# A gated mixer layer on eight cores: the adaLN modulation moved ahead of the transposes, its shift added by GpSimd, and the first weights cast on chip

## The chip, the cores and the metric

The kernel runs on the 8 NeuronCores of one Trainium2 chip. Each core computes one element of the batch and no core waits for another. A core has five engines with an instruction queue each: TensorE (PE in the profile; its weight loads are PEld), VectorE (DVE), ScalarE (ACT), GpSimd (POOL) and SyncE (SP, which here only issues DMAs). Instructions of one queue run in order; between queues they wait on semaphores. The metric is the device time of the slowest core in microseconds (us): 686.18 us, the median of 3 runs (685.82 to 687.73).

## What is computed

Cut to what matters (one layer, D = 1024, 2048 latent tokens and 256 context tokens per batch element):

```
shift, scale, gate = split(silu(c) @ ada_w + ada_b)      # once with c, once with c_ctx
hn = rmsnorm(h, norm_g) * (1 + scale) + shift            # x with c's row, ctx with c_ctx's
z  = hn @ w_in                                           # for ctx only the first 1024 columns
xa, ga, u, v, gb = split(z)                              # 1024 columns each
lru  = rg_lru_both_directions(short_conv(xa)) * silu(ga) # each scan starts from ctx's final state
sgu  = gelu(u) * mix_chunks_of_128(layernorm(gelu(v))) * silu(gb)
out  = rmsnorm(x + gate * (concat(lru, sgu) @ w_out), final_g)
```

The change is about the first three lines and the v columns of the fourth.

## The kernel before

The input is cut into 18 tiles of 128 tokens: 2 of context, then 16 of x, taken in pairs. The kernel has four stretches.

The head loads and prepares. GpSimd's queue issues the shift and scale columns of `ada_w` and the v columns of `w_in` as DMAs that write bf16 (L247, L248). SyncE issues the small parameters and the tiles (`xin`, six buffers, L197). ScalarE sums the squares of a tile (L400), VectorE scales the sum (L565), GpSimd takes the power -0.5 (L309), and VectorE multiplies the tile by it into `xs`, f32 (L572). TensorE multiplies `ada_w` with the two condition columns, 128 small matmuls (L810); the result has the feature on the partition.

The V stage follows. For a pair, TensorE transposes the two tiles in f32 (L799); ScalarE (L409) and VectorE (L579) read the transposed features out of PSUM, four chunks of 128 x 256 each, and apply scale and shift there as per-partition scalars, writing `xmT` in bf16. TensorE multiplies the pair with the v weights (L721), ScalarE applies the gelu (L330), VectorE takes mean and variance (L550, L552, L554), GpSimd the power -0.5 (L314), and VectorE normalises into `V` (L560). Inside this stage the first convolution of the recurrent group is made (L322, L481), and at its end the gate row `gx` (L839, L650). The table of what each engine does in pair `g` is written out by hand in `dve_program`, `act_program`, `pool_program` and `pe_program`; the context is pair 0 and is done in the head.

The main loop over 8 heads `h` (about 51 to 54 us each) makes gates, scans, `ga`, `u`, `gb` and the chunk mix. The tail makes the output projection and the last normalisation. PSUM is handed out by a list `fill` that names, for each of four pairs of banks, its uses in order; each use waits for the one before it (`pe_free`).

The lines that set the order around the change are TensorE's. `d_wv` is the landing of the v weights:

```
            e.wait_ge(d_wv, 16)
            for g in range(1, 9):
                if g <= 7:
                    pe_tr(e, g + 1)
                pe_v(e, 2 * g - 2)
                pe_v(e, 2 * g - 1)
```

## Time and profile before

| what | value |
|---|---|
| time, median of 3 runs | 686.18 us (685.82 to 687.73) |
| the profiled execution: first to last instruction of its slowest core (core 1) | 682.4 us |
| the same, the 8 cores | 674.5 to 682.4 us |
| busy: PE, DVE, ACT, POOL | 507.6 us (74%), 474.0 us (69%), 385.2 us (56%), 72.1 us (11%) |
| first matmul with the v weights (L721) | 67.30 us |
| end of the last normalisation into `V` (L560) | 149.84 + 0.81 = 150.65 us |
| first gate activation of the main loop (L368) | 154.89 us |

The profile gives no time of its own for the profiled execution beyond the span of 682.4 us; the median of the runs is 3.8 us longer than that span, for what lies around the first and the last instruction. "Busy" is what an engine's instructions took; a busy share is a mean over stretches with different limits, so the stretch that a change touches has to be read by itself. The chain of waits goes back from the last instruction to what released it, step by step.

### The profile page before, as it was taken

The numbers are of one execution on the slowest core, as the hardware profiler recorded it, in microseconds if no ns is written. First come the engines' busy times: TensorE is split into PE (matmuls) and PEld (weight loads), VectorE is DVE, ScalarE is ACT, GpSimd is POOL, SyncE is SP. The second block draws the span as 40 slices with busy tenths as digits, with TensorE's granted clock in tenths as the row PEclk, the third lists the DMA queues.
The fourth block names the chain that finished last, engine by engine and source line by source line (L and its number), as shares of the span: only waits on it lengthen the run. The fifth ranks groups of instructions, "written<-read, shape, count | busy, mean of one in ns | idle before, by whom it ended". The sixth has DMA issues, their size and how long they took to land.

```text
span 682.4 us, 7518 instructions; the slowest of 8 cores (674.5 to 682.4 us)
## 1 busy us (share of the span) xinstructions
PE 507.6 (74%) x2498; PEld 241.1 (35%) x2498; DVE 474.0 (69%) x449; ACT 385.2 (56%) x382; POOL 72.1 (11%) x108
## 2 busy tenths in 40 slices
PE   1223999998947948957967866966966944999994
PEld 0122545543513513523523422422422411444441
DVE  1112799870589789589689689689689686476555
ACT  2214666437777777786785895795795760122111
POOL 3002133121100110000000000000000000010000
PEclk9996999999979978878877979879879885999998
DMA  8999973024232219313311412312200296167432
GB/s 148 184 208 257 203 177 32 0 39 45 18 30 22 50 17 153 56 16 30 56 15 17 69 16 27 59 15 28 50 1 0 81 226 188 53 225 215 155 116 100
DMA packets 55014, 57.98 MB, mean 85 GB/s; under 512 B 40128, under 2 KB 40128, under 8 KB 54976
## 3 DMA queue, kind: packets, MB, share of 16 engines
q0 software_dynamic: 43888, 22.29, 27.5%
q1 hardware_dynamic: 11088, 35.21, 15.2%
q8 instruction: 21, 0.34, 0.2%
q14 instruction: 17, 0.14, 0.1%
HBM read 67.71 MB, written 12.06 MB: 117 GB/s over the span
## 4 chain that ended last, share of the span: by engine, by line
PE 43%; DVE 19%; issue 12%; ACT 11%; DMA 11%; another core or an unknown queue 2%; DVEq 0%; ACTq 0%; POOL 0%; POOLq 0%
PE ps L786 14%; PE ps L742 13%; PE ps L721 7%; DVE xc L481 6%; DMA adaW<-ada_w 6%; DVE ti L494 5%; DMA xmT<-w_out 5%; PE ps L772 4%; ACT ti L368 3%; DVE ps L536 3%; ACT tr L368 2%; ACT sp L347 2%; PE ps L799 2%; DVE ti L500 2%
## 5 line engine op out<-in xcount | busy, mean ns | idle before, releaser
L742 PE MATMUL ps<-xmT,wr 128*128 128x512 bf16 x768 | 205.9, 427 | 45.6 <-DVE xc L481 38.8
L742 PEld LDWEIGHTS ps<-xmT,wr 128*128 128x128 bf16 x768 | 81.1, 107 | 160.2 <-issue 92.3
L481 DVE SCALAR_TENSOR_TENSOR xc<-ps,par,xc 128x770 f32<-128x770 f32 x72 | 72.8, 1019 | 21.0 <-ACT xc L322 15.6
L772 PE MATMUL ps<-xcb,wg 128*128 128x512 bf16 (+1 forms) x160 | 43.6, 372 | 46.1 <-DVE xcb L488 24.4
L368 ACT ACTIVATE tr<-ps,der 128x1024 f32<-128x1024 f32 (+1 forms) x48 | 41.1, 899 | 47.8 <-DVE ti L500 38.7
L731 PE MATMUL ps<-xmT,wr 128*128 128x388 bf16 x384 | 64.9, 327 | 0.0
L531 DVE TENSOR_TENSOR gub<-gub,sp 128x1024 f32<-128x1024 f32 x16 | 19.6, 1226 | 62.9 <-ACT sp L347 62.9
L786 PE MATMUL ps<-W,V 128*128 128x512 bf16 x256 | 59.3, 379 | 0.2 <-DVE tr L688 0.2
L240 POOL DMA_DIRECT2D wr<-w_in x32 | 28.2, 881 | 294.6 <-PE ps L742 247.1
L721 PE MATMUL ps<-W,xmT 128*128 128x512 bf16 x256 | 57.7, 384 | 1.1 <-DVE Bt L588 0.7
L786 PE MATMUL ps<-xmT 128*128 128x512 bf16 x160 | 41.9, 394 | 19.0 <-DMA xmT<-w_out 19.0
L368 ACT ACTIVATE ti<-ps,der 128x1024 f32<-128x1024 f32 (+1 forms) x48 | 40.7, 900 | 14.4 <-PE ps L772 14.4
L731 PEld LDWEIGHTS ps<-xmT,wr 128*128 128x128 bf16 x384 | 37.1, 97 | 25.2
L799 PE MATMUL ps<-ystg,xs 128*128 128x128 f32 x144 | 22.5, 322 | 31.5 <-DVE xs L572 17.0
L471 ACT ACTIVATE gub<-tr 128x1024 f32<-128x1024 f32 x8 | 8.5, 1057 | 64.4 <-DVE tr L691 64.4
L500 DVE TENSOR_TENSOR ti<-ti,tr 128x2307 f32<-128x2307 f32 x16 | 40.3, 2552 | 2.6 <-ACT tr L393 2.6
L772 PEld LDWEIGHTS ps<-xcb,wg 128*128 128x128 bf16 x160 | 14.3, 99 | 73.8 <-issue 64.4
L494 DVE SCALAR_TENSOR_TENSOR ti<-ti,xc 128x2307 f32<-128x2307 f32 x16 | 40.2, 2555 | 0.0
L688 DVE TENSOR_TENSOR tr<-ps,wr 128x1024 f32<-128x1024 f32 x16 | 19.6, 1222 | 28.3 <-PE ps L786 28.3
L386 ACT ACTIVATE tr<-tr,der 128x2307 f32<-128x2307 f32 x16 | 37.0, 2311 | 1.5
L378 ACT ACTIVATE a<-tr,der 128x2307 f32<-128x2307 f32 x16 | 36.9, 2304 | 0.1
L514 DVE TENSOR_TENSOR_SCAN ti<-a,ti 128x2048 f32<-128x2048 f32 x8 | 35.9, 4485 | 0.9
(90 smaller groups left out, 687.0 us busy)
## 6 DMA issues: line engine op xcount, KB each, us to landing
xin<-x SPq DMA_DIRECT2D x16, 512.0 KB, 11.6
wr<-w_in POOLq DMA_DIRECT2D x32, 256.0 KB, 4.5
out<-tr SPq DMA_DIRECT2D x16, 512.0 KB, 3.0
adaW<-ada_w POOLq DMA_DIRECT2D x3, 2048.0 KB, 36.4
gub<-x SPq DMA_DIRECT2D x8, 512.0 KB, 4.7
a<-x SPq DMA_DIRECT2D x8, 512.0 KB, 5.0
yspill<-ystg SPq DMA_DIRECT2D x6, 512.0 KB, 2.6
xmT<-yspill SPq DMA_DIRECT2D x5, 512.0 KB, 15.1
```

Of the source, the lines that this page charges most:

```text
L368: e.activation(out=dst[:, c0:c1], in_=pslice(fpair("g", h, j), c1 - c0), func=AF.Tanh, scale=0.5, bias=der[:, hbo + col:hbo + col + 1]).th ...
L378: e.activation(out=a[:, 0:NV], in_=tr[:, 0:NV], func=AF.Exp, scale=der[:, Q_CH + col:Q_CH + col + 1], bias=der[:, Q_CH + col:Q_CH + col + ...
L386: e.activation(out=tr[:, 0:NV], in_=tr[:, 0:NV], func=AF.Exp, scale=der[:, Q_CL + col:Q_CL + col + 1], bias=der[:, Q_CL + col:Q_CL + col + ...
L481: e.scalar_tensor_tensor(out=xcp, in0=src[:, :, tp:tp + 385], scalar=par[:, P_CW + h * 4 + tp:P_CW + h * 4 + tp + 1], in1=xcp, op0=ALU.mul ...
L494: e.scalar_tensor_tensor(out=ti[:, 0:NV], in0=ti[:, 0:NV], scalar=1.0, in1=xc[:, 0:NV], op0=ALU.add, op1=ALU.mult).then_inc(v_w)
L500: e.tensor_tensor(out=ti[:, 0:NV], in0=ti[:, 0:NV], in1=trs[s % 2][:, 0:NV], op=ALU.mult).then_inc(v_u)
L721: i = e.matmul(pslice(c + hf * 512, 512), lhsT=xmT[:, k * XP + o:k * XP + o + 128], rhs=W16[:, k * 1024 + hf * 512:k * 1024 + (hf + 1) * 5 ...
L731: m = e.matmul(pslice(c + b * 512, 388), lhsT=wr[:, k * 128:(k + 1) * 128], rhs=xmT[:, k * XP + o:k * XP + o + 388], start=(k == 0), stop= ...
L742: m = e.matmul(pslice(c + b * 512, 512), lhsT=wr[:, slot * 1024 + k * 128:slot * 1024 + (k + 1) * 128], rhs=xmT[:, k * XP + o:k * XP + o + ...
L772: m = e.matmul(pslice(c + q0 - c0, q1 - q0), lhsT=wg2[:, wo:wo + 128], rhs=xcb[:, q0:q1], start=True, stop=True)
L786: m = e.matmul(pslice(opair(tg) + hf * 512, 512), lhsT=lt, rhs=wobs[kc // 8][:, o:o + 512], start=(first and kc == kcs[0]), stop=(last and ...
L799: i = e.transpose(out=pslice(c0, 128), in_=xs[:, b3 * D + k * 128:b3 * D + (k + 1) * 128], identity=ident)
```

## The change

The scale and shift are no longer applied behind the transposes, on partitions, but ahead of them, along a row.

- Head: `ada_w`'s 2048 columns are loaded by SyncE's queue in 8 blocks of 128 rows, in f32 (1 MB each), into four staging buffers that lie in `V`. ScalarE and VectorE cast half a block each to bf16 (`act_cast` L489, `dve_program` L711). TensorE multiplies each block with the condition spread over 128 columns, 8 matmuls of 512 columns a block (L954), so that scale and shift stand on every partition as a row of 1024 features; the bias comes in by a matmul with ones (L944). The v weights come the same way in four blocks of 1 MB, j = 8 to 11, and are cast by ScalarE (`act_wcast` L495) and VectorE (`dve_wcast` L685).
- VectorE makes the product rows `gmx` and `gmc` from the scale and a replicated `norm_g` (L715, L721); ScalarE copies the shift rows out of PSUM (L508, L510).
- `dve_xs` (L673) multiplies a tile by its norm and by the product row in one instruction; GpSimd's new `pool_xm` (L383) adds the shift row and writes bf16. TensorE transposes bf16 (L933), and ScalarE (L481) and VectorE (L679) copy one tile each out of PSUM, with one instruction of 128 x 1024.
- The context becomes the fifth of nine slots (`CSLOT` = 4) instead of the first pair. TensorE takes the halves of the first two v tiles in another order, so that the first half of the weights is used first.
- The gate row `gx` moves from the end of the V stage into the first round of the main loop: its weights are loaded after the V stage (L346), the 16 matmuls (L882) stand between the second and third part of `xa` of head 1, and VectorE's add (L782) behind `dve_fin` of head 0, ahead of `dve_w`.
- The exponential and logarithm of the recurrence's parameter move from the head to the end of the V stage on ScalarE, and the four small scalings that follow them on VectorE.

The core of the diff:

```
         def pool_program(e):
-            for sl in range(2):
-                e.dma_start(out=k3(adaW[:], 2048)[:, :, sl * 1024:(sl + 1) * 1024], in_=adawv[:, :, sl * 1024:(sl + 1) * 1024]).then_inc(d_ada[sl], 16)
-            e.dma_start(out=k3(W16[:], 1024), in_=winv[:, :, 3072:4096]).then_inc(d_wv, 16)
...
+        def pool_xm(e, t):
+            e.wait_ge(v_xs, t + 1)
+            e.wait_ge(a_sh, 2 if t // 2 == CSLOT else 1)
+            if t >= 4:
+                e.wait_ge(p_tr, t - 3)
+            e.tensor_tensor(out=xmb[:, (t % 4) * D:(t % 4 + 1) * D], in0=pr[:, (t % 3) * D:(t % 3 + 1) * D],
+                            in1=shc if t // 2 == CSLOT else shx[:], op=ALU.add).then_inc(g_xm)
...
+        def stage_in(e, j):
+            dst = adst[j % 4]
+            if j >= 4:
+                e.wait_ge(a_cast, j - 3)
+                e.wait_ge(v_cast, j - 3)
+            if j < 8:
+                e.dma_start(out=dst, in_=adaw_d[j * 128:(j + 1) * 128, 0:2 * D]).then_inc(d_stg[j % 4], 16)
+            else:
+                hf, kk = (j - 8) // 2, (j - 8) % 2
+                e.dma_start(out=k3(dst, 512), in_=winv[:, 4 * kk:4 * kk + 4, 3072 + hf * 512:3584 + hf * 512]).then_inc(d_stg[j % 4], 16)
...
+            for j in range(7):
+                stage_in(e, j)
+                if j == 1:
+                    e.dma_start(out=ngrep[:], in_=ngrep_d[:, :]).then_inc(d_ngr, 16)
+            tile_in(e, 0)
+            stage_in(e, 7)
+            tile_in(e, 1)
+            stage_in(e, 8)
+            stage_in(e, 9)
+            tile_in(e, 2)
+            stage_in(e, 10)
+            tile_in(e, 3)
+            stage_in(e, 11)
...
-            e.tensor_scalar(out=xs[:, b3 * D:(b3 + 1) * D], in0=xin[:, b6 * D:(b6 + 1) * D], scalar1=stat[:, 48 + t:49 + t], scalar2=None, op0=ALU.mult).then_inc(v_xs)
+            e.scalar_tensor_tensor(out=pr[:, b3 * D:(b3 + 1) * D], in0=xin[:, b6 * D:(b6 + 1) * D], scalar=stat[:, 48 + t:49 + t],
+                                   in1=gmc if t // 2 == CSLOT else gmx[:], op0=ALU.mult, op1=ALU.mult).then_inc(v_xs)
...
-            for k in range(4, 8):
-                e.tensor_scalar(out=xmT[:, k * XP + o0:k * XP + o0 + 256], in0=pslice(k * 256, 256), scalar1=der[:, gmo + k:gmo + k + 1],
-                                scalar2=der[:, sho + k:sho + k + 1], op0=ALU.mult, op1=ALU.add).then_inc(v_xm)
+            e.tensor_copy(out=k3(xmT[:], XP)[:, :, o0:o0 + 128], in_=k3(tps(s_)[:, D:2 * D], 128)).then_inc(v_xm)
...
+                if s_ <= 6:
+                    pool_xm(e, 2 * s_ + 4)
+                    pool_xm(e, 2 * s_ + 5)
...
+                    if h == 0:
+                        pe_gx(e)
```

Three places in the instruction order carry the argument. The first is GpSimd in one slot of the V stage. `st` is the normalisation's statistics, `ystg` here the root mean squares. Before:

```order
L309 TENSOR_TENSOR ystg<-ystg,der 128x1 [waits v_ms] x2
L314 TENSOR_TENSOR st<-st,der 128x1 [waits v_ve] x2
L309 TENSOR_TENSOR ystg<-ystg,der 128x1 [waits v_ms] x2
L314 TENSOR_TENSOR st<-st,der 128x1 [waits v_ve]
L243 DMA wg<-wg 128x4x128 x2
```

And now:

```order
L376 TENSOR_TENSOR ystg<-ystg,der 128x1 [waits v_ms] x2
L389 TENSOR_TENSOR st<-st,der 128x1 [waits v_ve]
L383 TENSOR_TENSOR xmb<-pr,shx 128x1024 [waits v_xs,a_sh,p_tr] x2
L389 TENSOR_TENSOR st<-st,der 128x1 [waits v_ve]
L376 TENSOR_TENSOR ystg<-ystg,der 128x1 [waits v_ms] x2
```

Two additions of 128 x 1024 now stand in GpSimd's queue between the powers, and the power of the pair's first tile stands behind them.

The second place is VectorE in the head, from the product row to the tiles of slot 1; `pr` holds first the cast blocks, then the products, and `W<-V` are the casts of the v weights. Before, the same stretch was:

```order
L579 TENSOR_SCALAR xmT<-ps,der 128x256 [waits v_gm,p_tr]
L579 TENSOR_SCALAR xmT<-ps,der 128x256 x3
L565 TENSOR_SCALAR ystg<-ystg 128x1 [waits a_ssq] x2
L579 TENSOR_SCALAR xmT<-ps,der 128x256 [waits p_tr]
L579 TENSOR_SCALAR xmT<-ps,der 128x256 x3
L572 TENSOR_SCALAR xs<-xin,ystg 128x1024 [waits g_rstd,p_tr] x2
```

And now:

```order
L721 TENSOR_TENSOR gub<-ps,sp 128x1024 [waits p_mod]
L685 CAST W<-V 128x4x512 [waits d_stg1,p_mod]
L662 TENSOR_SCALAR ystg<-ystg 128x1 [waits a_ssq]
L673 SCALAR_TENSOR_TENSOR pr<-xin,ystg,gmx 128x1024 [waits g_rstd]
L685 CAST W<-V 128x4x512 [waits d_stg3,p_mod]
L679 COPY xmT<-ps 128x8x128 [waits p_tr]
L662 TENSOR_SCALAR ystg<-ystg 128x1 [waits a_ssq]
L673 SCALAR_TENSOR_TENSOR pr<-xin,ystg,gmx 128x1024 [waits g_rstd,g_xm]
```

The copy of the first pair and the products of the fourth tile stand behind the cast of the last block of the v weights (`d_stg3`).

The third place is VectorE in the first round of the main loop, behind the second half of the chunk mix. Before:

```order
L536 SCALAR_TENSOR_TENSOR ps<-ps,par,Bt 128x1024 [waits p_mix]
L543 TENSOR_TENSOR V<-ps,gub 128x1024 [waits v_mx,v_gg]
L494 SCALAR_TENSOR_TENSOR ti<-ti,xc 128x2307 [waits a_gate,v_cv] x2
L481 SCALAR_TENSOR_TENSOR xc<-ps,par,xc 128x770 [waits a_tap]
L481 SCALAR_TENSOR_TENSOR xc<-ps,par,xc 128x770 [waits v_cv] x2
```

And now:

```order
L633 SCALAR_TENSOR_TENSOR ps<-ps,par,Bt 128x1024 [waits p_mix]
L640 TENSOR_TENSOR V<-ps,gub 128x1024 [waits v_mx,v_gg]
L782 TENSOR_TENSOR ti<-ps,ti 128x1024 [waits p_gx,d_bg]
L591 SCALAR_TENSOR_TENSOR ti<-ti,xc 128x2307 [waits a_gate,v_cv] x2
L578 SCALAR_TENSOR_TENSOR xc<-ps,par,xc 128x770 [waits a_tap]
```

The add of the gate row, which waits for TensorE's 16 matmuls, stands ahead of the two long instructions that open the scans' work.

## Rows read from the trace of the kernel before

**Rows 1.** Busy time of each engine in stretches, the V stage (us; x counts instructions).
```profile
80.00:144.00 64.00, 62.86 (x342) 34.25 (x341) 57.39 (x122) 34.89 (x54) 18.00 (x27) 1.00 0.38 72
```

**Rows 2.** The page's DMA queues: packets, MB, share of 16 engines' span.
```profile
q0 software_dynamic: 43888, 22.29, 27.5%
q1 hardware_dynamic: 11088, 35.21, 15.2%
```

**Rows 3.** The page's DMA issues: count, KB, us from issue to landing.
```profile
par<-cT SPq DMA_DIRECT2D x1, 8.0 KB, 1.6
```

**Rows 4.** Timeline at the start of the V stage: start, us, instruction [idle before].
```profile
63.86 3.65 PE L799 MATMUL ps<-ystg,xs 128*128 128x128 f32 x16 [11.39 <-DMA W<-w_in]
67.30 8.07 PE L721 MATMUL ps<-W,xmT 128*128 128x512 bf16 x32
```

**Rows 5.** Timeline of VectorE in one slot of the V stage.
```profile
85.25 1.29 DVE L550 BATCH_NORM_STATS2 st<-adaW 128x6 f32<-128x512 f32 x2 [0.28 <-ACT adaW L330]
...
87.07 0.81 DVE L560 TENSOR_SCALAR V<-adaW,st 128x1024 bf16<-128x1024 f32 x1
87.80 0.21 DVE L565 TENSOR_SCALAR ystg<-ystg 128x1 f32<-128x1 f32 x2
87.92 1.89 DVE L579 TENSOR_SCALAR xmT<-ps,der 128x256 bf16<-128x256 f32 x4
89.73 1.41 DVE L572 TENSOR_SCALAR xs<-xin,ystg 128x1024 f32<-128x1024 f32 x2
91.05 0.81 DVE L560 TENSOR_SCALAR V<-adaW,st 128x1024 bf16<-128x1024 f32 x1
91.77 0.69 DVE L550 BATCH_NORM_STATS2 st<-adaW 128x6 f32<-128x512 f32 x1
```

**Rows 6.** Timeline of TensorE: the transposes of two pairs that follow each other.
```profile
75.21 1.91 PE L799 MATMUL ps<-ystg,xs 128*128 128x128 f32 x16
...
83.86 1.91 PE L799 MATMUL ps<-ystg,xs 128*128 128x128 f32 x16
```

**Rows 7.** Timeline of GpSimd in the V stage.
```profile
85.11 0.55 POOL L314 TENSOR_TENSOR st<-st,der 128x1 f32<-128x1 f32 x1 [4.45 <-DVE st L554]
...
87.26 1.04 POOL L314 TENSOR_TENSOR st<-st,der 128x1 f32<-128x1 f32 x1
...
105.04 1.81 POOL L240 DMA_DIRECT2D wr<-w_in  x2
```

**Rows 8.** Timeline of VectorE beside the last of those.
```profile
106.17 1.20 DVE L560 TENSOR_SCALAR V<-adaW,st 128x1024 bf16<-128x1024 f32 x1
```

**Rows 9.** GpSimd's groups by shape: count | busy us, mean ns of one | idle before.
```profile
L252 POOL TENSOR_SCALAR_AFFINE_SELECT ystg<-ystg 128x128 f32<-128x128 f32 x1 | 0.3, 292 | 0.2 <-POOL ystg L250 0.2
L250 POOL MEMSET ystg<- 128x128 f32 x1 | 0.3, 253 | 0.0
L36 POOL MEMSET const-float32-0.0<- 128x1 f32 x1 | 0.1, 98 | 0.5 <-issue 0.5
```

**Rows 10.** VectorE's groups by shape.
```profile
L699 DVE SCALAR_TENSOR_TENSOR tr<-tr,st,wr 128x1024 f32<-128x1024 f32 x16 | 20.6, 1284 | 13.1 <-POOL st L305 13.1
L688 DVE TENSOR_TENSOR tr<-ps,wr 128x1024 f32<-128x1024 f32 x16 | 19.6, 1222 | 28.3 <-PE ps L786 28.3
L488 DVE CAST xcb<-xc 128x2307 bf16<-128x2307 f32 x8 | 11.1, 1383 | 1.7 <-DVE xc L481 1.6
```

**Rows 11.** Timeline from the end of the V stage to the first gate.
```profile
149.84 0.81 DVE L560 TENSOR_SCALAR V<-adaW,st 128x1024 bf16<-128x1024 f32 x1
...
151.12 1.28 ACT L353 ACT_TABLE_LOAD   x1 [6.03 <-PE ps L742]
...
154.89 2.12 ACT L368 ACTIVATE tr<-ps,der 128x1024 f32<-128x1024 f32 x2 [1.45 <-PE ps L772]
```

**Rows 12.** The same timeline in the first round of the main loop.
```profile
178.08 8.07 PE L731 MATMUL ps<-xmT,wr 128*128 128x388 bf16 x48
...
185.38 5.02 DVE L494 SCALAR_TENSOR_TENSOR ti<-ti,xc 128x2307 f32<-128x2307 f32 x2
```

More of the change, by code:

```diff
@@ L147, in build_nc, with xpair @@
         GPIECES = ((0, 1024), (1024, 2048), (2048, NV))
+        CSLOT = 4
+        def xpair(slot):
+            return slot if slot < CSLOT else slot - 1
         fill = []
         nf = 0
-        for g in range(1, 9):
-            more = {3: [("bt", 0, 0)], 4: [("xa", 0, 0)], 6: [("xa", 0, 1)], 8: [("xa", 0, 2), ("gx", 0, 0)]}.get(g, [])
-            for x in [("v", 2 * g - 2, 0), ("v", 2 * g - 1, 0)] + more:
+        for s_ in range(9):
+            mine = [] if s_ == CSLOT else [("v", 2 * xpair(s_), 0), ("v", 2 * xpair(s_) + 1, 0)]
+            mine += {2: [("bt", 0, 0)], 5: [("xa", 0, 0)], 7: [("xa", 0, 1)], 8: [("xa", 0, 2)]}.get(s_, [])
+            for x in mine:
@@ L208, in sync_program @@
+            e.dma_start(out=sbrep, in_=sbrep_d[:, :]).then_inc(d_sb, 16)
+            e.dma_start(out=par[:, P_CW:P_CW + 32], in_=cwT_d[:, :]).then_inc(d_conv, 16)
+            e.dma_start(out=par[:, P_CB:P_CB + 8], in_=cbT_d[:, :]).then_inc(d_conv, 16)
+            for t in range(6, 18):
+                tile_in(e, t)
+            e.wait_ge(v_vh, 16)
+            e.dma_start(out=bgrep, in_=bgrep_d[:, :]).then_inc(d_bg, 16)
             e.wait_ge(v_gx, 1)
@@ L335, in act_u @@
                 e.wait_ge(v_bt, 8)
-                e.wait_ge(d_gxs, 16)
             else:
@@ L367, in act_gate @@
                 e.wait_ge(v_y, h - 1)
+            if gate == 1 and q == 0 and h == 1:
+                e.wait_ge(d_gxs, 16)
             e.activation(out=dst[:, c0:c1], in_=pslice(fpair("g", h, j), c1 - c0), func=AF.Tanh, scale=0.5,
@@ new lines, in dve_program @@
+            dve_xs(e, 2)
+            dve_wcast(e, 1, 1)
+            dve_xm(e, 0)
+            dve_ms(e, 3)
+            dve_xs(e, 3)
+            for s_ in range(9):
+                if s_ >= 1 and s_ - 1 != CSLOT:
+                    dve_bn(e, 2 * xpair(s_ - 1) + 1)
+                    dve_vhat(e, 2 * xpair(s_ - 1))
+                if s_ == 3:
+                    dve_bt(e)
+                if s_ == 6:
+                    e.wait_ge(d_conv, 32)
+                    dve_conv(e, 0, 0)
+                if s_ == 8:
+                    dve_conv(e, 0, 1)
+                if s_ <= 6:
+                    dve_ms(e, 2 * s_ + 4)
+                    dve_ms(e, 2 * s_ + 5)
+                if s_ <= 7:
+                    dve_xm(e, s_ + 1)
+                if s_ <= 6:
+                    dve_xs(e, 2 * s_ + 4)
+                    dve_xs(e, 2 * s_ + 5)
+                if s_ >= 1 and s_ - 1 != CSLOT:
+                    dve_vhat(e, 2 * xpair(s_ - 1) + 1)
+                if s_ != CSLOT:
+                    dve_bn(e, 2 * xpair(s_))
@@ L666, in dve_program @@
                 dve_fin(e, h, 1)
+                if h == 0:
+                    e.wait_ge(p_gx, 1)
+                    e.wait_ge(d_bg, 16)
+                    e.tensor_tensor(out=gxt, in0=pslice(fpair("gx", 0, 0), 1024), in1=bgrep, op=ALU.add).then_inc(v_gx)
                 dve_w(e, s)
@@ L752, in pe_ga, with pe_gx @@
             pe_half(e, "ga", h, i, 1, 3, d_rga).then_inc(p_ga)
+        def pe_gx(e):
+            c = pe_free(e, "gx", 0, 0)
+            e.wait_ge(d_adg, 16)
+            for hf in range(2):
+                for k in range(8):
+                    i = e.matmul(pslice(c + hf * 512, 512), lhsT=csb[:, k * 128:(k + 1) * 128], rhs=W16[:, k * 1024 + hf * 512:k * 1024 + (hf + 1) * 512],
+                                 start=(k == 0), stop=(k == 7))
+            i.then_inc(p_gx)
         def pe_mix(e, h, i):
@@ new lines, in pe_program @@
+            e.wait_ge(a_row, 1)
+            for v in range(2):
+                for r in range(4):
+                    c = v * 2048 + r * 512
+                    o = D + r * 512 if r < 2 else (r - 2) * 512
+                    i = e.matmul(pslice(c, 512), lhsT=onesf, rhs=adrow[:, o:o + 512], start=True, stop=False)
+            i.then_inc(p_row)
+            e.wait_ge(v_csb, 16)
+            for k in range(8):
+                e.wait_ge(a_cast, k + 1)
+                e.wait_ge(v_cast, k + 1)
+                for v in range(2):
+                    for r in range(4):
+                        c = v * 2048 + r * 512
+                        o = D + r * 512 if r < 2 else (r - 2) * 512
+                        i = e.matmul(pslice(c, 512), lhsT=(csb, ccb)[v][:, k * 128:(k + 1) * 128],
+                                     rhs=adab[k % 3][:, o:o + 512], start=False, stop=(k == 7))
+                        if k == 7 and r % 2 == 1:
+                            i.then_inc(p_mod)
+                if k < 7:
+                    i.then_inc(p_mk)
```

434 lines of the change are left out of this document (235 added, 199 removed).

## The prediction

> **What bounds the kernel now.** Read the head first, since the change begins there. In the timeline TensorE stands idle for 11.39 us until the v weights have landed, and only then begins the third pair's transposes, at 63.86, and the V stage proper, at 67.30 [rows 4]. All weights there come through GpSimd's software queue. The page's queue lines give its speed: 22.29 MB in 27.5% of 682.4 us is 0.119 MB/us of bf16 written, which is 0.238 MB/us of f32 read; the hardware queue moved 35.21 MB in 15.2%, which is 0.339 MB/us [rows 2]. So the head is bound by loading.
>
> Then read the V stage by the stretch view: of 64 us TensorE is busy for 62.86, VectorE for 57.39, GpSimd for 18.00 [rows 1]. TensorE sets the pace (two pairs' transposes begin 8.65 us apart [rows 6]), but VectorE is close behind it. Its slot, by starts in the timeline: statistics of one tile 1.82 (85.25 to 87.07), normalising 0.72 (91.05 to 91.77), scalings 0.12 (87.80 to 87.92), four copies out of PSUM 1.81 (87.92 to 89.73), two products 1.32 (89.73 to 91.05) [rows 5]. Twice 1.82, twice 0.72, and 0.12, 1.81 and 1.32 are 8.3 us. Whoever adds a microsecond to VectorE's slot lengthens the stage.
>
> Last, read GpSimd beside VectorE, the view that decides. A power takes 0.55 us at 85.11, with VectorE's statistics beside it [rows 7, 5]. The one that starts at 87.26, beside VectorE's normalising at 87.07 for 0.81 [rows 5], takes 1.04: it ends 0.42 after VectorE's instruction has ended. It also goes the other way: beside GpSimd's two DMA issues that end at 106.85 [rows 7], the same normalising takes 1.20 instead of 0.81 [rows 8]. So GpSimd and a VectorE instruction of this kind do not run together; one waits until the other is through. Before, that costs nothing, since GpSimd's instructions are short.
>
> The Trainium skill, "SBUF — State Buffer", section "Who interferes with whom", says that the two share a pair of ports, taken as an exclusive lock for a whole instruction, and that a VectorE instruction with two SBUF inputs also contends with a GpSimd instruction that reads SBUF. The 1.04 us agree with its first half; the second half no run here shows yet. By it the time would be the sum below, 704.5; without its second half it would be the first rival's, 693.
>
> **The head.** Up to the last block of v weights SyncE now issues 8 + 4 blocks of 1.049 MB, one replicated row and four tiles of 0.524 MB: 15.2 MB. At 0.339 MB/us that is 44.8 us; before, 18.4 MB (the three weight loads of 13.1, eight tiles, two rows) landed by about 63.3, 0.29 MB/us with the start in it, which would make 52.4. I take 0.33, near the hardware queue's own row, 46.1 us, and 3.6 us for the first issues and the last landing (1.6 for a small one [rows 3]): 49.7, ends 48 and 54. Casts, matmuls by block and the products of the first tiles lie under this loading.
>
> Behind that landing VectorE's order has the cast (1.383 x 2048/2307 = 1.23 [rows 10]), then the copy, then the scaling that lets GpSimd take the fourth tile's power; GpSimd adds the third tile, VectorE multiplies the fourth, GpSimd adds it, TensorE transposes, and only then come the first v matmuls. Prices. The copy of 128 x 1024 out of PSUM: an instruction that reads as much from there takes 1.22 [rows 10], the same work in four pieces 1.81 and a read from SBUF 0.72 [rows 5]; 1.22, one instruction being nearest, ends 0.72 and 1.81. The product with two SBUF inputs: 1.28, the same form and shape [rows 10]. The addition on GpSimd is not in the trace. From below: a memset grows by (253 - 98)/127 = 1.22 ns an element, 1.35 us for 1024 without reading anything; from above: the select grows by (292 - 98)/127 = 1.53 ns with one source, and if a second costs as much, 3.2 us [rows 9]. I take 2.3, the middle, since the nearest row has one of its two sources. So 1.23 + 1.22 + 0.55 + 2.3 + 1.28 + 2.3, 0.5 for 8 transposes (388 columns take 8.07/48 = 0.168 [rows 12], so 128 columns 0.06) and 0.7 for hand-overs: 10.1. The V stage starts at 59.8 instead of 67.30: **-7.5 us**.
>
> The Trainium skill, "GPSIMD Engine Reference", section "Performance versus the Vector engine", gives 4497 ns for an f32 addition of 2048 and advises VectorE for such work; an estimate from it is 2.25 us for 1024, which would make the sum 704.0.
>
> **The V stage.** On VectorE it lasted from 67.30 to the last normalising's end at 150.65 [rows 4, 11], 83.35 us. Changes:
> - copies: 7 x 1.81 become 8 x 1.22 (the context now falls inside): -2.9;
> - products: 12 x 0.66 become 14 x 1.28: +10.0;
> - three powers (1.65) now stand between a slot's scaling and its additions; the copy covers 1.22, the third holds up the first product: 7 x 0.4 = +2.8;
> - the additions: when the two products are through, GpSimd takes the first addition, and the normalising that follows on VectorE waits for its end. Five of the nine slots have that normalising: 5 x 2.3 = +11.5. The second addition lies beside statistics, which left the power at 85.11 alone [rows 5, 7];
> - behind the context's slot there are no statistics: the copy of the next pair waits for two additions, one normalising and the transposes (2.3 + 0.7 + 2.3 + 0.5 = 5.8), against 3.0 of own work: +2.8.
>
> Together +24.2: a full slot on VectorE becomes 3.64 + 1.44 + 0.12 + 1.22 + 0.4 + 2.56 + 2.3 = 11.7 us. TensorE's, at most the old 8.65 [rows 6], falls under it, so what TensorE saves on transposes is worth nothing. ScalarE copies half as often, off the path. The stage ends at 59.8 + 107.6 = 167.4.
>
> **To the first gate.** Before 154.89 - 150.65 = 4.24, under TensorE's matmuls for `gx` and `ga`. Now these are through, but ScalarE waits for the last normalising and four small scalings (0.5), loads a table (1.28) and makes one half of `ga` (1.06, as each of the two activations at 154.89) [rows 11], 0.1 of hand-over: 2.9. -1.3. The exponential and logarithm lie under the last convolution.
>
> **The first round.** Two thirds of the 48 `xa` matmuls that start at 178.08 take until 183.46; 16 of 512 columns for `gx`, at 0.222 by the same measure, take 3.5; they, the add of 1.22 and hand-overs hold `dve_w` (L494) until 188.3 instead of 185.38 [rows 12, 10]: +2.9. Its weights are loaded 25 us earlier. Nothing else in the loop or the tail changes.
>
> Sum: -7.5 + 24.2 - 1.3 + 2.9 = +18.3. The profiled execution's span of 682.4 becomes 700.7; the median stands 3.8 us above the span, so **704.5 us**.
>
> **Rivals.**
> *Products run beside additions.* If only instructions like the normalising are blocked, an addition starts behind the first product, the waits shrink by 1.3 in five slots, at the context and in the head, and the third power costs nothing: -6.5 - 1.3 - 1.3 - 2.8 = -11.9, **693**. For it: only the normalising is seen to wait. Against it: a product reads SBUF twice.
> *GpSimd is slower.* At 3.2 us for an addition, 0.9 more in five slots, twice at the context and twice in the head: +8.1, **713**. For it: its powers of one element need 0.55.
> *No blocking at all, and a quick copy: faster.* All exclusion in the sum is 11.5 + 2.8 + 2.8 and 1.3 in the head, 18.4: without it the change is worth 704.5 - 18.4 = 686, and where the copy also takes 0.72, 8 x 0.5 less, **682**. It decides from the point where VectorE's waits behind additions sum to less than 18 us minus what the copies save. For it: VectorE's statistics left GpSimd's power at 0.55. Against it: rows 7 and 8.
> *The load is not quicker.* At 0.29 MB/us the last block lands at 54: +4.3, **709**; it lies in the range.
>
> **How the numbers follow.** The forecast has 0.56, of it and the slow load together; products beside additions 0.18; slower additions 0.12; no blocking 0.14, of which 0.08 end more than 0.3% below. A measurement of this kernel can tell about 0.3%, 2.1 us, from no change. So faster 0.08, same 0.06, slower 0.86. The range reaches from 690, under the first rival, to 716, over the second with a late load.
>
> **What would show it.** Right: the last v block lands near 50 us and L844 starts near 60; L383 takes 2 to 2.6 us; L657 behind two L673 starts only when an L383 ends; slots of 11 to 12 us; TensorE idle a third of the V stage; the first gate some 15 us late; 3 us more in the first round, none later. Wrong: slots near 9 us with L657 or L673 inside an L383, or an L844 start before 55.

## The result

The changed kernel takes **709.89 us** (median of 4 runs, 708.55 to 710.23) against 686.12 for the kernel before on the same chip: a ratio of 1.0334, 95% interval 1.0317 to 1.0351, 23.8 us slower. The forecast was 704.5 in a range of 690 to 716. The direction and the main mechanism (additions on GpSimd that shut VectorE out) held. The sum was 5.4 us short, and it is luck that it came out so near: misses of both signs stood in it, and one step of the reasoning on TensorE failed.

The span of the slowest core went from 682.4 to 706.9 us, +24.5 (forecast 700.7); the median stands 3.0 us above that span, not 3.8. By place, from the timelines of that core:

| stretch | forecast | measured |
|---|---|---|
| start to first v matmul | -7.5 | 67.30 to 63.72: -3.6 |
| V stage, to the last normalising's end | +24.2 | 83.35 to 112.25: +28.9 |
| from there to the first gate | -1.3 | 4.24 to 2.77: -1.5 |
| first gate to the first long instruction of the scans | +2.9 | 30.49 to 33.33: +2.8 |
| rest | 0 | 497.0 to 494.8: -2.2 |

The -2.2 of the rest lies within the spread of the eight cores (490.8 to 497.4 before, 490.8 to 494.8 now).

The page of the changed kernel: two DMA queues that answer to [rows 2], then the groups of the addition on GpSimd and of TensorE's transposes (count | busy us, mean ns of one | idle before in all, and by releaser).

```profile
q0 software_dynamic: 40768, 15.99, 21.0%
q1 hardware_dynamic: 14210, 48.31, 20.5%
...
L383 POOL TENSOR_TENSOR xmb<-pr,shx 128x1024 bf16<-128x1024 f32 x16 | 45.3, 2845 | 8.1 <-DVE pr L673 8.1
L933 PE MATMUL ps<-ystg,xmb 128*128 128x128 bf16 x144 | 14.7, 267 | 42.2 <-POOL xmb L383 42.2
```

The software queue moves 6.3 MB less, the hardware queue 13.1 MB more. An addition takes 2.85 us on the mean, waits within it included, and TensorE stood idle for 42.2 us in front of transposes that waited for one. That idle time is new with the change.

The head, in the timeline of all engines (start, us, instruction, idle before and releaser), from the last cast of the v weights to the first v matmul:

```profile
54.15 1.23 DVE L685 CAST W<-V 128x2048 bf16<-128x2048 f32 x1 [4.21 <-DMA V<-w_in]
55.30 0.68 DVE L679 COPY xmT<-ps 128x1024 bf16<-128x1024 bf16 x1
...
56.70 2.34 POOL L383 TENSOR_TENSOR xmb<-pr,shx 128x1024 bf16<-128x1024 f32 x1
...
56.90 3.22 DVE L673 SCALAR_TENSOR_TENSOR pr<-xin,ystg,gmx 128x1024 f32<-128x1024 f32 x1 [0.86 <-POOL ystg L376]
...
60.32 2.34 POOL L383 TENSOR_TENSOR xmb<-pr,shx 128x1024 bf16<-128x1024 f32 x1 [1.28 <-DVE pr L673]
...
63.72 1.06 PE L844 MATMUL ps<-W,xmT 128*128 128x512 bf16 x2
```

Read the product L673: it starts 0.2 us behind an addition and takes 3.22 us instead of 1.24, ending when the addition has ended and its own work is done. So not the normalising alone is shut out by an addition: a product with two SBUF inputs is too.

One full slot of the V stage, to be read beside [rows 5, 7]:

```profile
77.03 0.68 DVE L679 COPY xmT<-ps 128x1024 bf16<-128x1024 bf16 x1
77.54 1.06 POOL L376 TENSOR_TENSOR ystg<-ystg,der 128x1 f32<-128x1 f32 x2 [2.44 <-DVE ystg L662]
78.26 2.48 DVE L673 SCALAR_TENSOR_TENSOR pr<-xin,ystg,gmx 128x1024 f32<-128x1024 f32 x2 [0.55 <-POOL ystg L376]
78.57 1.38 POOL L389 TENSOR_TENSOR st<-st,der 128x1 f32<-128x1 f32 x1
79.92 5.78 POOL L383 TENSOR_TENSOR xmb<-pr,shx 128x1024 bf16<-128x1024 f32 x2
...
80.66 2.84 DVE L657 TENSOR_SCALAR V<-gv,st 128x1024 bf16<-128x1024 f32 x1
...
83.42 1.27 DVE L647 BATCH_NORM_STATS2 st<-gv 128x6 f32<-128x512 f32 x2
...
87.88 0.68 DVE L679 COPY xmT<-ps 128x1024 bf16<-128x1024 bf16 x1
```

Copy to copy it is 10.85 us (forecast 11.7; before 8.65, by the transposes of [rows 6]). The normalising at 80.66 takes 2.84 instead of 0.81, so it waits 2.03; the power at 78.57 takes 1.38 instead of 0.55 beside a product; the statistics at 83.42 run beside an addition at their own length. The Trainium skill, "SBUF — State Buffer", section "Who interferes with whom", says that whoever takes the shared port pair first holds it for its whole instruction, and that a VectorE instruction with two SBUF inputs contends with a GpSimd instruction that reads SBUF; the 3.22, the 2.84 and the 1.38 agree with both halves.

Of the signs that the prediction named, two missed: TensorE stood idle for 22% of the V stage (busy 87.1 of 112.25 us), not a third, and the first gate came 23.9 us late, not some 15.

One thing to know for the experiments: in several of their executions some cores ran rounds of the main loop, well behind the change, at a lower granted clock and longer (in the run with the gate row's later add 0.73 to 0.79 on one core and 0.90 to 0.93 on another, which ended 14 us sooner), so whole times carry that, and what an edit does is read from the stretch that it touches, on all eight cores.

### The profile page after: what moved, and what is told of

It is laid out like the page before. It is cut to its first block, busy times and chain, and to the rows that moved or that the text cites. A ratio compares the mean times of both kernels' runs of the same rounds, so it can differ in the third digit from the quotient of the medians.

```text
span 706.9 us, 7562 instructions; the slowest of 8 cores (701.0 to 706.9 us)
## 1 busy us (share of the span) xinstructions
PE 526.8 (75%) x2450; PEld 239.1 (34%) x2450; DVE 495.1 (70%) x438; ACT 392.1 (55%) x368; POOL 121.9 (17%) x125
## 4 chain that ended last, share of the span: by engine, by line
PE 37%; DVE 20%; issue 14%; ACT 12%; DMA 11%; POOL 4%; SPq 1%; DVEq 1%; ACTq 0%; POOLq 0%
PE ps L918 14%; PE ps L865 12%; DVE xc L578 6%; PE ps L844 5%; DVE ti L591 5%; DMA xmT<-w_out 5%; DMA V<-ada_w 3%; PE ps L904 3%; ACT ti L444 3%; ACT tr L444 2%; POOL xmb L383 2%; DMA V<-w_in 2%; DVE ps L633 2%; DVE ti L597 2%; ACT sp L419 2%
## 5 line engine op out<-in xcount | busy, mean ns | idle before, releaser
L865 PE MATMUL ps<-xmT,wr 128*128 128x512 bf16 x768 | 200.4, 418 | 44.8 <-DVE xc L578 36.4
L865 PEld LDWEIGHTS ps<-xmT,wr 128*128 128x128 bf16 x768 | 79.3, 105 | 155.1 <-issue 84.9
L844 PE MATMUL ps<-W,xmT 128*128 128x512 bf16 x256 | 63.1, 407 | 2.9 <-DVE xc L578 1.9
L383 POOL TENSOR_TENSOR xmb<-pr,shx 128x1024 bf16<-128x1024 f32 x16 | 45.3, 2845 | 8.1 <-DVE pr L673 8.1
L854 PEld LDWEIGHTS ps<-xmT,wr 128*128 128x128 bf16 x384 | 37.0, 97 | 27.2 <-issue 2.1
L933 PE MATMUL ps<-ystg,xmb 128*128 128x128 bf16 x144 | 14.7, 267 | 42.2 <-POOL xmb L383 42.2
L405 ACT ACTIVATE gv<-ps 128x1024 f32<-128x1024 f32 x16 | 16.3, 1025 | 45.2 <-PE ps L844 45.2
L804 DVE TENSOR_TENSOR tr<-ps,wr 128x1024 f32<-128x1024 f32 x16 | 19.5, 1222 | 28.9 <-PE ps L918 28.9
L844 PEld LDWEIGHTS ps<-W,xmT 128*128 128x128 bf16 x256 | 26.1, 104 | 36.8 <-issue 12.4
```

The source lines that it names most:

```text
L383: e.tensor_tensor(out=xmb[:, (t % 4) * D:(t % 4 + 1) * D], in0=pr[:, (t % 3) * D:(t % 3 + 1) * D], in1=shc if t // 2 == CSLOT else shx[:], ...
L844: i = e.matmul(pslice(c + hf * 512, 512), lhsT=xmT[:, k * XP + o:k * XP + o + 128], rhs=W16[:, k * 1024 + hf * 512:k * 1024 + (hf + 1) * 5 ...
L854: m = e.matmul(pslice(c + b * 512, 388), lhsT=wr[:, k * 128:(k + 1) * 128], rhs=xmT[:, k * XP + o:k * XP + o + 388], start=(k == 0), stop= ...
L865: m = e.matmul(pslice(c + b * 512, 512), lhsT=wr[:, slot * 1024 + k * 128:slot * 1024 + (k + 1) * 128], rhs=xmT[:, k * XP + o:k * XP + o + ...
```

## Experiments

Twelve kernels were run. The table has the lowest and highest of the eight cores, in us, from their timelines. The code of the edits is shortened, and rows shown are of a run's slowest core where nothing else is said.

| kernel | first v matmul | V stage | ratio to before (95%) |
|---|---|---|---|
| before | 66.5 to 69.3 | 82.1 to 83.5 | 1 |
| changed | 62.4 to 64.0 | 112.1 to 113.2 | 1.033 (1.032 to 1.035) |
| no addition | 56.1 to 58.3 | 93.8 to 95.2 | 1.018 (1.009 to 1.028) |
| constant written instead | 57.6 to 59.8 | 100.3 to 102.9 | 1.015 (1.010 to 1.020) |
| addition on VectorE | 59.2 to 60.9 | 103.6 to 105.6 | 1.021 (1.017 to 1.025) |
| normalising first | 60.8 to 62.5 | 116.6 to 118.6 | 1.046 (1.044 to 1.047) |
| and powers first | 60.7 to 63.2 | 115.8 to 121.9 | 729 to 733 us, see below |
| TensorE's order | 61.1 to 62.5 | 102.4 to 104.3 | 1.036 (1.032 to 1.039) |
| all three orders | 60.8 to 62.6 | 101.8 to 103.0 | 1.029 (1.022 to 1.035) |
| bias row in bf16 | 61.1 to 63.1 | 112.0 to 117.8 | 1.033 (1.030 to 1.036) |
| gate row's add later | 61.3 to 63.2 | 112.7 to 114.1 | 1.047 (1.042 to 1.052) |
| before, bf16 transposes | 64.3 to 66.1 | 79.2 to 81.0 | 0.993 (0.991 to 0.995) |
| before, hardware-queue loads | 60.6 to 63.8 | 82.1 to 83.0 | 0.991 (0.988 to 0.994) |
| before, both | 57.4 to 60.0 | 81.1 to 83.7 | 0.985 (0.979 to 0.990) |

**What does an addition cost?** First leave it out, then put a write of no use in its place.

```
 dve_xs:  -  out=pr[...]            +  out=xmb[...]          # the product writes the bf16 row
 pool_xm: -  e.tensor_tensor(out=xmb, in0=pr, in1=shx, op=add)
          +  nothing                (first run)
          +  e.memset(pr[:, 0:1840], 0.0).then_inc(g_xm)     (second run)
```

> The shift's addition is left out: VectorE's product writes the bf16 row itself, GpSimd adds nothing, so the output lacks the shift. Theory L (GpSimd's addition and VectorE's SBUF instructions exclude each other): the five normalisings that stood behind the products fall from 2.83 to 0.81 us, the powers beside the products stay stretched, a slot falls from 10.9 to about 8.5 us, the head loses two additions (5 us) and the context slot two (4 to 5 us); with five to seven slots that is 24 us, so about 686 us. Rival Q (no exclusion; the additions only lengthen the row's way through GpSimd's queue): only the head and the context slot gain, 8 us, about 702 us, and the normalising behind the products still takes over 2 us.

> As the run without the addition, but GpSimd writes a constant of 128 x 1840 f32 into an unused tile at the addition's place in its queue, waiting for the product and releasing the transposes as the addition did (the output lacks the shift). By the rows of before such a write takes about 2.3 us, as long as the addition, and reads nothing. Theory L in its wide form (any GpSimd work on SBUF shuts VectorE's out): as the changed kernel, 707 to 711 us, the normalising behind the products at 2.8 us. Theory L in its narrow form (only GpSimd's reading does): the normalising at 0.81 us, and what is left over the run without the addition is the way through the queue in the head and the context slot, 692 to 700 us. Rival Q: as the changed kernel in time, with the normalising stretched by something else than the addition.

Without it the stage is 18.2 us shorter than the changed kernel's (94.5 against 112.7 on the mean of the cores), and the head 6 us: by place the 24 us of theory L, with a slot of 8.49 us. The first gate is back at 152.8 to 155.9, where the kernel before has it (153.1 to 155.9). The whole time is not the 686 us of L: 692.6 and 701.9 us in two executions. In the one profiled, the three cores with a mean clock above 0.9 end at 678.5 to 682.3 us, as before, and the five below it at 683.3 to 700.3. The slot of this run, VectorE only:

```profile
71.86 2.48 DVE L668 SCALAR_TENSOR_TENSOR xmb<-xin,ystg,gmx 128x1024 bf16<-128x1024 f32 x2 [0.20 <-POOL ystg L376]
74.26 0.81 DVE L652 TENSOR_SCALAR V<-gv,st 128x1024 bf16<-128x1024 f32 x1
74.98 1.28 DVE L642 BATCH_NORM_STATS2 st<-gv 128x6 f32<-128x512 f32 x2
```

and the same place with the constant:

```profile
73.19 2.48 DVE L672 SCALAR_TENSOR_TENSOR xmb<-xin,ystg,gmx 128x1024 bf16<-128x1024 f32 x2 [0.20 <-POOL ystg L376]
...
75.59 1.42 DVE L656 TENSOR_SCALAR V<-gv,st 128x1024 bf16<-128x1024 f32 x1
...
74.83 3.75 POOL L383 MEMSET pr<- 128x1840 f32 x2
```

The normalising is 0.81 behind the products without an addition and 1.42 with the constant. So it is shut out even by a GpSimd instruction that only writes: neither form of theory L as I had put it, though the time (692.5 and 697.2 us) lies where the narrow form had it. The products are not: their 2.48 for two stands, though the write begins 0.8 us before they end. As a like-for-like test the run is weaker than meant, since the write took 1.69 us (3.38 for an undisturbed pair) and not the addition's 2.34.

Not all of the stage's growth is the additions': without them it is still 11.8 us longer than before (94.5 against 82.7). An estimate from the rows puts that down to the products (14 x 1.24 - 12 x 0.66 = +9.4), the copies (-7.2) and VectorE's waits for the gelu of v (16.2 against 6.8 us in all); no run takes these apart.

**Does the work or the engine cost?** The addition moves to VectorE, behind the products.

```
 dve: dve_xs(2s+4); dve_xs(2s+5)   +  dve_ad(2s+4); dve_ad(2s+5)   # the same tensor_tensor
```

> The shift's addition moves from GpSimd to VectorE, behind the products. VectorE gets 18 instructions of about 1.25 us. Theory L: it loses five waits of 2.03 us and some of the head's and the context slot's way (2.34 against 1.25 us for each of four additions in line, 4 us), and gains 2.5 us in each of seven slots: +17 - 10 - 4, about 713 us, 708 to 716. Rival Q (no exclusion): no wait goes, only the 4 us of the way: about 723 us.

VectorE has 18 x 1.2 us more to do, and the stage is 8 us shorter than the changed kernel's; the ratio 1.021 is below what both theories allowed (698 us, not 708 to 716 or 723). Its slot was as long as before the move (74.26 to 85.01, 10.75), near what theory L reckons (10.85 - 2.03 + 2.35 = 11.2); what I had reckoned too small is that the row's way (product, addition, transposes) shrinks: in the stage VectorE waits 10.8 us for the gelu of v instead of 19.1, and 1.7 for transposes instead of 7.1, at its start, behind the context's slot and at its end:

```profile
75.15 2.48 DVE L669 SCALAR_TENSOR_TENSOR pr<-xin,ystg,gmx 128x1024 f32<-128x1024 f32 x2 [0.20 <-POOL ystg L377]
77.55 2.35 DVE L677 TENSOR_TENSOR xmb<-pr,shx 128x1024 bf16<-128x1024 f32 x2
79.82 0.81 DVE L653 TENSOR_SCALAR V<-gv,st 128x1024 bf16<-128x1024 f32 x1
```

An addition takes 1.18 us here and 2.34 on GpSimd. The rule of the Trainium skill, "GPSIMD Engine Reference", section "Performance versus the Vector engine", that VectorE is for elementwise work, holds by this run: GpSimd's help cost the stage 8 us more than 14 additions of 1.18 us on VectorE do.

**Is it only the wait?** If the 2.03 us of five normalisings were all, an order without them would give 10 us back.

```
 dve, slot s: -  dve_xs; dve_xs; dve_vhat(odd tile)   +  dve_vhat(odd tile); dve_xs; dve_xs
 pool, slot s (second run only):
   -  rstd; rstd; vrs(odd); xm; xm; vrs(even)   +  vrs(odd); rstd; rstd; xm; vrs(even); xm
```

> VectorE's normalising of the odd tile is issued ahead of the slot's two products instead of behind them; behind the products come then the statistics, which ran beside additions unstretched (1.27 us for two). Theory L: the wait of 2.03 us goes in five slots, so 10 us less, about 700 us. Rival Q, or a stage that is bound by TensorE's and the additions' chain and not by VectorE: within 2 us of the changed kernel, 710 us.

> Built on the run in which VectorE normalises ahead of the products (its stage took 117.7 us, its slot 11.85). In GpSimd's queue the power of the even tile moves from behind both additions to between them, and the power of the odd tile from behind the next two row powers to ahead of them. Nothing is added or left out. Theory C (the slot is a loop through GpSimd's queue: row powers, products, additions, power, normalising, and it was the power in line behind the additions that took the freed wait's place): the waits of 1.55 and 1.2 to 1.5 us in front of the two normalisings go, the slot falls to about 9.5 us, the stage to 101 to 105, the time to 1.018 to 1.025 of the kernel before. Rival X (the additions' 4.7 us a slot are taken from VectorE in whatever order, since its products and normalisings can't run beside them): the slot stays above 10.9 us, the stage above 111, the time at 1.03 or more.

Both expectations fell. With the normalising first the stage grew by 5.0 us, its slot to 11.84. Its rows, VectorE and then GpSimd:

```profile
78.93 0.81 DVE L657 TENSOR_SCALAR V<-gv,st 128x1024 bf16<-128x1024 f32 x1 [1.52 <-POOL st L389]
79.66 2.48 DVE L673 SCALAR_TENSOR_TENSOR pr<-xin,ystg,gmx 128x1024 f32<-128x1024 f32 x2
...
87.26 1.27 DVE L657 TENSOR_SCALAR V<-gv,st 128x1024 bf16<-128x1024 f32 x1 [1.55 <-POOL st L389]
...
81.20 5.44 POOL L383 TENSOR_TENSOR xmb<-pr,shx 128x1024 bf16<-128x1024 f32 x2 [2.38 <-DVE pr L673]
86.60 0.55 POOL L389 TENSOR_TENSOR st<-st,der 128x1 f32<-128x1 f32 x1
```

The wait for the lock is gone, and in its place VectorE waits 1.52 and 1.55 us for powers that stand in GpSimd's queue behind the additions (11.0 us in eight such waits). Moving the powers forward takes those waits away (0.7 us is left), and the next loop closes, in rows of core 1:

```profile
88.30 7.07 PE L844 MATMUL ps<-W,xmT 128*128 128x512 bf16 x32
...
93.19 1.28 DVE L647 BATCH_NORM_STATS2 st<-gv 128x6 f32<-128x512 f32 x2
...
95.97 2.35 POOL L383 TENSOR_TENSOR xmb<-pr,wr 128x1024 bf16<-128x1024 f32 x1
...
98.91 7.07 PE L844 MATMUL ps<-W,xmT 128*128 128x512 bf16 x32
```

Now the second addition stands behind the power, the power behind the statistics, those behind the v matmuls (by way of the gelu), and the next v matmuls in TensorE's queue behind the transposes of that second addition: 10.6 us round. That this order is the cause is argued from the rows here and tested by the next edit. On two cores, at a mean clock of 0.89, the stage took 115.8 and 116.0 us, on the other six, at 0.83 to 0.86, 121.0 to 121.9 (729 to 733 us in all, so no ratio says what the edit alone does). By the stage rival X's number stands, but not its reason, since the named waits did go.

**And TensorE's queue?** The transposes of the next pair move between the two tiles of v matmuls (in the first slot and the context's they stay ahead). Then the three orders together.

```
 pe, slot s: -  pe_tr(s+1); pe_v(n); pe_v(n+1)   +  pe_v(n); pe_tr(s+1); pe_v(n+1)
```

> In TensorE's queue the transposes of the next pair stand between the two tiles of v matmuls of the present pair, instead of ahead of both. In the changed kernel TensorE stood idle for 24.8 us of the V stage in front of transposes that waited for additions, with v matmuls behind them that were ready. Theory T (part of the stage's length is these v matmuls in line behind the additions, above all at its start, behind the context's slot and at its end): the stage falls from 112.5 to 104 to 107 us and the time by 6 to 8 us, to 1.022 to 1.025 of the kernel before. Rival V (the loop of products, additions, power and normalising between VectorE and GpSimd alone sets the stage): the idle time of TensorE moves, the stage stays within 2 us, 1.031 to 1.035.

> The changed kernel with the three orders together: VectorE normalises ahead of the products, GpSimd's powers stand ahead of and between the additions, TensorE's transposes of the next pair stand between the two tiles of v matmuls. Theory C with T: the gains add for the most part, a stage of 96 to 100 us and 1.010 to 1.018 of the kernel before, still slower than it, since two products of 1.24 us with two inputs stand where two scalings of 0.66 stood and the additions are still there. Rival X: the stage stays at the 104 us of the new TensorE order alone or above, 1.022 or more.

Theory T's stage came just below its forecast of 104 to 107, 9.2 us shorter on the mean of the cores. The waits of the stage, in the changed kernel (first two rows; its 22.2 is what the expectation has as 24.8) and with the new order, both on core 1 (us in total, times, longest us):

```profile
PE ps L933 <- POOL xmb L383: 22.2, 9, 6.8
DVE st L647 <- ACT gv L405: 19.1, 7, 5.1
```

```profile
DVE st L647 <- ACT gv L405: 9.3, 3, 5.4
PE ps L933 <- POOL xmb L383: 9.1, 6, 2.6
```

TensorE waits 13 us less for additions and VectorE 10 us less for the gelu of v. The whole time did not follow (1.036, where T had 1.022 to 1.025): four cores, at a mean clock of 0.895 to 0.907, end at 687 to 694 us, the other four, at 0.873 to 0.889, at 700 to 705. Whether that is chance or follows from the edit is open. All three orders bring the slot to 9.7 us (copies at 78.26 and 87.95), near the 9.5 of theory C, but the stage only to 102.4, between the two expectations, with the time on rival X's side. The first slot and the context's, where VectorE waits 5.24 us for transposes, grow by 1.2 and 1.1 us, and in the first three slots the lock is back at the other tile's normalising, 1.80 to 2.07 us instead of 0.81. Beside the other two orders TensorE's is worth some 13 us of stage (from 115.8 and 116.0, on the two cores at 0.89, to 101.8 to 103.0), so the loop of the v matmuls is what bound the run without it.

**The head.** The bias row's eight f32 matmuls took 13.99 us, and the matmuls of the first blocks stood behind them; in bf16 they take 3.57.

```
 act: -  adrow (f32) + 1        +  adrb (bf16) = adrow + 1
 pe:  -  lhsT=onesf, rhs=adrow  +  lhsT=ones_b[0:1, :], rhs=adrb
```

> The bias row of the modulation is cast to bf16 and its eight matmuls by a row of ones run in bf16 instead of f32 (they took 13.99 us in the changed kernel, and the first blocks' matmuls and so the staging buffers stood behind them). Theory H (the load was late because the staging buffers came free late): the last cast of the v weights moves from 54.2 to about 50.5 us, the first v matmul from 63.7 to about 60, the time falls by 3 to 4 us, to 1.028 of the kernel before. Rival D (the queue's own rate sets the landing): the eight matmuls shrink but the last cast stays within 1 us of the other runs of this head (50.6 to 54.2), 1.033 of the kernel before.

Theory H falls, rival D stands: the last cast starts at 51.1 to 53.5 us, as in the other kernels with this head. In the changed kernel the stretches of the head show why (span, PE, PEld, DVE, ACT, POOL busy, clock, share of the DMA engines, GB/s):

```profile
5.00:15.00 10.00, 9.25 (x11) 3.81 (x12) 3.46 (x15) 2.72 (x3) 0.00 (x0) 1.00 0.99 286
15.00:25.00 10.00, 10.00 (x20) 3.24 (x19) 1.39 (x2) 2.12 (x2) 0.00 (x0) 1.00 1.00 334
...
45.00:52.00 7.00, 2.02 (x16) 1.53 (x16) 2.29 (x3) 4.02 (x6) 3.55 (x2) 0.50 1.00 322
```

The DMA engines are full throughout; buffers that come free earlier find no free engine.

**The gate row.** Its add moves behind the two long instructions.

```
 dve, h = 0: -  add(gxt); dve_w; dve_w   +  dve_w; dve_w; add(gxt)
```

> The add of the gate row moves behind the two long VectorE instructions that open the scans' work in the first round; TensorE's order stays. Theory G (the gate row's matmuls and add hold up the first round by 2.9 us and nothing gives it back): the first long instruction starts 29 to 30.5 us behind the first gate instead of 32 to 33.3, the time falls by 2.9 us, to 1.029 of the kernel before. Rival B (a later wait of the loop takes it back): the first long instruction starts earlier, but the rest of the run is longer by as much, 1.033.

The first long instruction starts 29.1 to 30.4 us behind the first gate on all eight cores (changed: 32.0 to 33.3), and on the cores with the loop at 0.89 the rest takes 487.9 to 493.8 us, no longer than the changed kernel's 490.8 to 494.8: theory G by its place. The whole time, 1.047, does not show it and is longer than the changed kernel's: each of its executions had a core at a mean clock of 0.834 to 0.857, and whether the edit brings that about is open.

**The parts alone.** What is left of the change without rows and additions, put on the kernel before.

```
 transposes: -  xs F32; transpose(out=pslice(c0, 128), identity=ident)
             +  xs BF16; transpose(out=tps(gi, c0, 128), identity=identb)  # bf16, two pairs deep
 loads:      -  gpsimd: dma(adaW[:, :, 0:1024]); dma(adaW[:, :, 1024:2048]); dma(W16)  # these cast
             +  sync: 12 dma(adst[j % 4]) of f32; ScalarE and VectorE cast half a block each
```

> The kernel before with one part of the change alone: the scaled rows are written in bf16 and transposed in bf16, two pairs deep in the same four banks; gain and shift stay in the copies out of PSUM, the loads and the gate row as before. Theory P (before, TensorE sets the V stage's pace and VectorE follows closely): transposes cost 0.86 us less a pair (1.91 against 1.05 for sixteen) and VectorE's copies from bf16 somewhat less than 1.81, so 0.6 to 1.0 us a pair in eight pairs: 5 to 8 us less, 0.988 to 0.993 of the kernel before. Rival W (VectorE's 8.3 us a slot is the bound as soon as TensorE gets quicker, and copies from bf16 are no quicker): 2 to 3 us less, 0.996 to 0.998.

> The kernel before with the load part of the change alone: the modulation weights and the v weights come as f32 through the hardware queue into four staging buffers and are cast on chip, half of each block on ScalarE and half on VectorE; modulation in columns, f32 transposes and the gate row stay as before; the exponential and logarithm move behind the V stage. Theory D (the load is bound by the DMA engines' 0.325 MB/us, and ends at 52 us here as in the changed kernel): behind the last cast there are only the first v matmuls, so the V stage starts at 55 to 58 instead of 67.3 and its length stays; 9 to 11 us less, 0.984 to 0.988 of the kernel before. Rival M (128 small matmuls behind the last modulation block, the two tables' work behind the stage, or the tiles that now come later take it back): a start of 61 or later or a longer stage, 0.993 to 1.003.

> The kernel before with both parts, the loads through the hardware queue and the bf16 transposes, and neither row products nor additions nor the moved gate row. If the two gains add, the 5.0 us of the bf16 transposes and 9 to 11 of the loads give 0.977 to 0.981 of the kernel before, 670 us; if they overlap or the load's gain is lost, 0.987 to 0.993.

The bf16 transposes alone give 0.993, in time theory P at its lower end, but by half for a reason that P did not have: on the mean of the cores the stage is 2.3 us shorter, which is rival W's 2 to 3, and the first v matmul comes 2.2 us sooner. W's reason fell, since VectorE's four copies from bf16 take 1.35 us instead of 1.89 [rows 5]. The loads alone give 0.991, less than theory D's 0.984 to 0.988: the last cast is where D has it (49.6 to 52.9), but the v matmuls start at 60.6 to 63.8, because the squares of the next tiles, their powers and products, and then the transposes come behind it in line:

```profile
52.91 0.69 DVE L221 CAST W<-V 128x1024 bf16<-128x1024 f32 x1 [2.96 <-DMA V<-w_in]
...
58.65 1.86 DVE L615 TENSOR_SCALAR xs<-xin,ystg 128x1024 f32<-128x1024 f32 x2
...
59.90 3.65 PE L848 MATMUL ps<-ystg,xs 128*128 128x128 f32 x16 [9.04 <-DVE xs L615]
```

That is rival M's start, with D's sign. Both together, 0.985 (675.2 us in the middle of 4 runs), are faster than either kernel, between the two forecasts. In time the gains add within their intervals; by place they do not: on the mean of the cores the first v matmul comes 8.6 us sooner than before, and the stage is only 0.4 shorter.

## Why the prediction was right, and where not

**Right by mechanism.** GpSimd's addition takes 2.34 us (forecast 2.3) and shuts out what it was said to; the waits of five normalisings are 5 x 2.03 = 10.2 us (11.5). Products of 1.24 (1.28), the way to the first gate of 2.77 (2.9) and the first round's +2.8 (+2.9; on the eight cores 29.0 to 31.6 us before, 32.0 to 33.3 now) came as worked out. That the products are blocked too, the point on which the first rival hung, is settled by the 3.22 us in the head. Without the additions the stage loses 18.2 us, and the sum had 11.5 + 2.8 + 2.8 = 17.1 for them; this nearness is partly luck. By the rows of the two slowest cores leaving them out takes away 10.2 us of blocked normalisings, 2.1 of waits at the context's slot, about 1 in front of products, and 4.9 at the end of the stage, which the sum did not have.

**Copies, -2.9: mis-sized.** They take 0.68, not 1.22, so 8 x 0.68 - 7 x 1.81 = -7.2. I took the row nearest in form, which read f32; the new ones read bf16. The Trainium skill, "VectorE: DVE Perf Modes", section "Why PSUM operands drop a tier", keeps an f32 source in PSUM at the single rate and allows a 16-bit one the double; 0.68 against [rows 10]'s 1.22 agrees, and so, with one form on both sides, do the four copies of 1.35 us from bf16 and 1.89 from f32.

**Context's slot, +2.8: mis-sized.** VectorE waits there 3.34 us for transposes, then 2.64 and 1.59 for the gelu of v: 7.6 us.

```profile
121.77 0.69 DVE L679 COPY xmT<-ps 128x1024 bf16<-128x1024 bf16 x1 [3.34 <-PE ps L933]
...
127.48 1.29 DVE L647 BATCH_NORM_STATS2 st<-gv 128x6 f32<-128x512 f32 x2 [2.64 <-ACT gv L405]
...
130.93 1.28 DVE L647 BATCH_NORM_STATS2 st<-gv 128x6 f32<-128x512 f32 x2 [1.59 <-ACT gv L405]
```

I had the first wait and not that TensorE's v matmuls start late in turn.

**End of the stage: missing.** I reckoned it as VectorE's work alone. But the last v matmuls stand behind the transposes of the last pair and those behind additions, and then VectorE waits for them:

```profile
146.09 9.52 PE L844 MATMUL ps<-W,xmT 128*128 128x512 bf16 x32
...
153.43 1.29 DVE L647 BATCH_NORM_STATS2 st<-gv 128x6 f32<-128x512 f32 x2 [4.83 <-ACT gv L405]
...
156.89 1.29 DVE L647 BATCH_NORM_STATS2 st<-gv 128x6 f32<-128x512 f32 x2 [1.59 <-ACT gv L405]
...
167.96 1.29 DVE L647 BATCH_NORM_STATS2 st<-gv 128x6 f32<-128x512 f32 x2 [2.77 <-ACT gv L405]
```

and the same waits in the kernel before:

```profile
135.73 1.29 DVE L550 BATCH_NORM_STATS2 st<-adaW 128x6 f32<-128x512 f32 x2 [1.07 <-ACT adaW L330]
...
142.64 1.29 DVE L550 BATCH_NORM_STATS2 st<-adaW 128x6 f32<-128x512 f32 x2 [1.19 <-ACT adaW L330]
```

They sum to 4.83 + 1.59 + 2.77 = 9.2 us, against 1.07 + 1.19 before. Without additions they are 4.3, with TensorE's new order 3.9. The step that failed is that TensorE's slot "falls under it, so what TensorE saves on transposes is worth nothing": its length does fall under VectorE's, but its order held VectorE up. The run with TensorE's new order shows that this order is worth 9 us of stage. TensorE was also slower: the 32 matmuls at 146.09 took 9.52 us at a granted clock of 0.74, against 8.07 at 0.88 in [rows 4]. The clock of the whole stage was 0.87 on the mean, between its levels of 1.2 and 2.4 GHz (0.5 and 1), with TensorE idle again and again in front of additions; in [rows 1], busy for 62.86 of 64 us, it was 1.00.

**Third powers, +2.8: another cause.** VectorE waits 0.55, 0.30, 0.57, 0.33 and 0.22 us in front of products in the five slots that have a third power, instead of 7 x 0.4. But the releaser is the row power L376, which the shorter copy no longer covers (one of 1.22 us from 77.03 would have lasted to 78.25, where the product starts at 78.26). The third power, L389, holds no product up (2.48 us for two) and is in four of the five slots itself held up by one, 1.37 to 1.44 us instead of 0.55.

The misses -4.3, +4.8 and +6.9, with -1.4 on the waits and -0.8 in front of products, make +5.2; the stage missed by +4.7, and the difference is not assigned.

**Head, -7.5: mis-sized.** The way behind the last cast was right (9.57 us from 54.15 to 63.72, forecast 10.1); the landing was 4.4 us late, at the slow end I had given: the rival "the load is not quicker" was right on it, and that its 709 us is also near the measured time is chance, as it carries the other misses. Full engines move 286 GB/s from 5 to 15 us and 322 to 334 from there to 52 us, not 330 throughout. The tiles and parameters that are issued behind the last block share the engines with it: by these stretches 15.9 MB had been moved at 54.15, not 15.2, which by an estimate at 0.33 MB/us is 2 of the 4.4 us.
